# Two joined transformer blocks on one core: the seams between matmul stages rebuilt

### What does this kernel compute?

```python
# first block
h = rms_norm(x) * (1.0 + sc1) + sh1
u, v, z, xbc, dt_raw, gate_a, gate_b = split(h @ w_in)
y_a = sgu_branch(u, v, ...)                 # (512, 1024)
y_b = ssd_branch(z, xbc, dt_raw, ...)       # (512, 2048)
mixed = sigmoid(gate_a) * (y_a @ w_branch_gm) + sigmoid(gate_b) * (y_b @ w_branch_ssm)
x = x + g1 * (mixed @ w_out)
h2 = rms_norm(x) * (1.0 + sc2) + sh2
x = x + g2 * (square(relu(h2 @ w_ff1)) @ w_ff2)
x = rms_norm(x, final_norm_w)
# second block
h = rmsnorm(x, norm_gain_2)
z = h @ w_in_2
...                                         # pooling branch, rwkv7 recurrence with low-rank decay
x = x + y @ w_out_2
return rmsnorm(x, final_gain_2)

def rms_norm(x, w):
    return x * rsqrt(mean(x * x, axis=-1) + 1e-6) * w
```

### Which lines change?

Five pieces:

- Gates to `ba`: ScalarE copies the high part of each block of `YA` as soon as the last gate tile has used that block of `Hh`, and VectorE splits it at once; the splits of `R2` for the next projection are spread over the `ba` tiles.
- `sums`: seven of the eight squares go through the vector sum; the last square is summed over partitions by matmuls of its own into the same bank. `spread`: four matmuls of a broadcast column against the identity instead of a diagonal matrix.
- The two norms after `f2` take one root: `r = sqrt((s1 * 1e-6 + s2) / D + 1e-12)`.
- `gemm_two`: two weight tiles in turn at each channel block, for `f1` 0 and 1 and for `lr`, `k` 0. The steps of `k` 0 then follow without matmuls between them; TensorE's pieces of `prep(0)` move from steps 4, 6, 13 to 12, 14, 21; `head_sums(("hv", 0))` stays at step 31. `rwkv(0)` starts 7 steps later.
- `keep_busy`: matmuls whose result nobody reads, between the parts of the two norms.

```diff
-        gemm(("lr", 0), Hh, Hl, B_H3)
+        gemm_two((("lr", 0), ("k2", 0)), Hh, Hl, B_H3)
...
-                gemm((n + "2", m), Hh, Hl, None, ALL)
+                if (n, m) == ("k", 0):
+                    for _ in ALL:
+                        step()
+                else:
+                    gemm((n + "2", m), Hh, Hl, None, ALL)
...
+        def gemm_two(names, xh, xl, base):
+            for name in names:
+                pe.wait_ge(*ring[name][1:])
+                pe.wait_ge(s_whi, last_tile(name))
+                pe.wait_ge(s_wlo, last_tile(name))
+            for k in range(KT):
+                pe.wait_ge(s_hi, base + k + 1)
+                for i, name in enumerate(names):
+                    bank, s = ring[name][0], tile0[name] % 3
+                    pe.matmul(bank[:, :], whi[s][:, k, :], xh[:, k, :], start=k == 0, stop=False)
+                    if i == 0:
+                        pe.wait_ge(s_lo, base + k + 1)
+                    pe.matmul(bank[:, :], whi[s][:, k, :], xl[:, k, :], start=False, stop=False)
+                    last = pe.matmul(bank[:, :], wlo[s][:, k, :], xh[:, k, :], start=False, stop=k == KT - 1)
...
+        def keep_busy(n):
+            for _ in range(n):
+                pe.matmul(h4(BK[4][:, :]), identb[:, :], identb[:, :].unsqueeze(1).to_broadcast([P, 4, P]),
+                          start=True, stop=True)
...
-        def sums(n, src, sq, ac):
+        def sums(n, src, ac):
             bank, fs, fv = ring[("sums", n)]
             pe.wait_ge(fs, fv)
-            pe.wait_ge(s_sq, sq)
             pe.wait_ge(s_acc, ac)
             for c in range(NC):
-                ms = pe.matmul(bank[:, c:c + 1], src[:, c * 128:(c + 1) * 128], ones[:, 0:1], start=True, stop=True)
+                pe.matmul(bank[:, c:c + 1], src[:, c * 128:(c + 1) * 128], ones[:, 0:1], start=c == 0, stop=False,
+                          skip_group_check=True)
+
+        def sums_last(n, src, sq):
+            bank = ring[("sums", n)][0]
+            pe.wait_ge(s_sq, sq)
+            for c in range(NC):
+                ms = pe.matmul(bank[:, c:c + 1], src[:, c * 128:(c + 1) * 128], ones[:, 0:1], start=False, stop=True,
+                               skip_group_check=True)
             ms.then_inc(s_sums, 1)
...
-            pe.matmul(bank[:, :], ones[:, :], src[:, :], start=True, stop=True).then_inc(s_spread, 1)
+            for c in range(NC):
+                ms = pe.matmul(bank[:, c * 128:(c + 1) * 128], small[:, at + c:at + c + 1].to_broadcast([P, P]), ident[:, :],
+                               start=True, stop=True)
+            ms.then_inc(s_spread, 1)
...
+        sums(0, acc, 6)
+        pe.wait_ge(s_sgq, 8)
+        keep_busy(2)
+        sums_last(0, tmp[1], 8)
+        keep_busy(3)
+        spread(0, 24)
+        keep_busy(6)
...
         def prep(f):
-            late = 4 if f == 0 else 0
+            late = 12 if f == 0 else 0
...
-                if s == 13:
+                if s == (13 if f else 21):
                     pe.wait_ge(s_kq, f + 1)
...
+                if (kind, m) == ("gb", 7):
+
+                    for k in range(KT):
+                        act.wait_ge(s_hfree, k + 1) if k < 7 else act.wait_ge(s_tile, last_tile((kind, m)))
+                        act.wait_ge(s_ya, k + 1)
+                        act.activation(Hh[:, k, :], YA[:, k, :], ACTF.Copy).then_inc(s_hi, 1)
...
-                if f == 0 and s in (1, 3, 4, 5, 34, 35, 36, 37):
-                    x_scaled((1, 3, 4, 5, 34, 35, 36, 37).index(s))
+                if f == 0 and 34 <= s < 38:
+                    x_scaled(s - 34)
+                if f == 1 and s in (0, 1, 5, 6):
+                    x_scaled(4 + (0, 1, 5, 6).index(s))
```

More of the change, by code:

```diff
@@ L31 @@
 K7 = (0, 1, 2, 4, 5, 6, 3)
+REST = 7
 def build_program(nc, A, out, blocks):
@@ L72, in build_program @@
     rb = sb("rb", [P, T])
-    EPS, GEPS, warm = small[:, 0:1], small[:, 1:2], small[:, 60:61]
+    EPS, GEPS, EPS2, warm = small[:, 0:1], small[:, 1:2], small[:, 2:3], small[:, 60:61]
     YB, = region(0, ("YB", [P, 16, T]))
@@ L242, in build_program @@
     s_xt, s_sq, s_acc, s_sums, s_sqrt, s_rstd = (sem(n) for n in ("s_xt", "s_sq", "s_acc", "s_sums", "s_sqrt", "s_rstd"))
-    s_diag, s_spread, s_nb = sem("s_diag"), sem("s_spread"), sem("s_nb")
+    s_spread, s_nb, s_hfree = sem("s_spread"), sem("s_nb"), sem("s_h_free")
     s_relu, s_f2 = sem("s_relu"), sem("s_relu2")
@@ L310, in build_program @@
             turn(("f2", 8 * f + m), s_xt, 8 + 8 * f + m + 1)
[L311 to L314, removed]
+    turn(("sums", 1), s_sqrt, 3, 1)
+    turn(("sums", 2), s_x2, 1, 2)
+    turn(("spread", 1), s_nb, 16, 2)
+    turn(("spread", 2), s_xr, 1, 1)
     padn, shiftn, nt2 = {("lr", 0): 1}, {("lr", 0): 1}, 0
@@ L538, in drain, with gemm @@
                 pass
-        def gemm(name, xh, xl, base=None, at=(), order=None):
+        def gemm(name, xh, xl, base=None, at=(), order=None, free=False):
             bank, fs, fv = ring[name]
@@ L560, in gemm @@
                         last.then_inc(s_tile, 1)
+                    elif free:
+                        last.then_inc(s_hfree, 1)
                     if k in at:
@@ L563, in gemm @@
             return bank
+        def gemm_two(names, xh, xl, base):
[12 more added lines that the diff above has]
+                    last = pe.matmul(bank[:, :], wlo[s][:, k, :], xh[:, k, :], start=False, stop=k == KT - 1)
+                    if k == KT - 1:
+                        last.then_inc(s_tile, 1)
+        def keep_busy(n):
+            for _ in range(n):
+                pe.matmul(h4(BK[4][:, :]), identb[:, :], identb[:, :].unsqueeze(1).to_broadcast([P, 4, P]),
+                          start=True, stop=True)
         pe.wait_ge(s_const, 2)
@@ L790, in pe_program @@
         for q, (kind, m) in enumerate(MODS):
-            gemm((kind, m), Hh, Hl, B_YA if kind == "ba" else None)
+            gemm((kind, m), Hh, Hl, B_YA if kind == "ba" else None, free=(kind, m) == ("gb", 7))
             if kind == "u" and m > 0 or (kind, m) == ("ga", 0):
@@ L807, in pe_program, with spread @@
             gemm(("wo", m), R2h, R2l, B_MX)
-        def sums(n, src, sq, ac):
+        def sums(n, src, ac):
             bank, fs, fv = ring[("sums", n)]
             pe.wait_ge(fs, fv)
-            pe.wait_ge(s_sq, sq)
             pe.wait_ge(s_acc, ac)
             for c in range(NC):
-                ms = pe.matmul(bank[:, c:c + 1], src[:, c * 128:(c + 1) * 128], ones[:, 0:1], start=True, stop=True)
+                pe.matmul(bank[:, c:c + 1], src[:, c * 128:(c + 1) * 128], ones[:, 0:1], start=c == 0, stop=False,
[6 more added lines that the diff above has]
+                               skip_group_check=True)
             ms.then_inc(s_sums, 1)
-        def spread(n, src):
+        def spread(n, at):
             bank, fs, fv = ring[("spread", n)]
             pe.wait_ge(fs, fv)
-            pe.wait_ge(s_diag, n + 1)
-            pe.matmul(bank[:, :], ones[:, :], src[:, :], start=True, stop=True).then_inc(s_spread, 1)
-        sums(0, acc, 8, 7)
-        spread(0, rb)
+            pe.wait_ge(s_rstd, (1, 3, 4)[n])
+            for c in range(NC):
[9 more added lines that the diff above has]
+        keep_busy(6)
         for f in range(2):
-            for m in range(16):
+            if f == 0:
+                gemm_two((("f1", 0), ("f1", 1)), Hh, Hl, B_H2)
+            for m in range(2 - 2 * f, 16):
                 gemm(("f1", 16 * f + m), Hh, Hl, B_H2)
@@ L831, in pe_program @@
                 gemm(("f2", 8 * f + m), YBh, YBl, B_FF + 16 * f)
-        sums(1, acc, 24, 20)
-        sums(2, rb, 24, 21)
+        sums(1, acc, 17)
+        sums(2, rb, 18)
+        keep_busy(1)
+        sums_last(1, tmp[0], 23)
+        keep_busy(2)
+        sums_last(2, tmp[1], 24)
+        keep_busy(3)
         bd = Z["bd"]
-        spread(1, acc)
-        spread(2, rb)
+        spread(1, 28)
+        spread(2, 24)
+        keep_busy(4)
         def low_rank(f, q, name):
@@ L903, in natural @@
                 ms.then_inc(s_nt, 1)
+            for i in range(REST if f == 0 else 0):
+                yield
             pe.wait_ge(s_rec, f + 1)
@@ L1078, in pe_program @@
         gemm(("o7", 7), Hh, Hl)
-        sums(3, acc, 32, 28)
+        bank, fs, fv = ring[("sums", 3)]
+        pe.wait_ge(fs, fv)
+        pe.wait_ge(s_sq, 32)
+        pe.wait_ge(s_acc, 25)
+        for c in range(NC):
+            ms = pe.matmul(bank[:, c:c + 1], acc[:, c * 128:(c + 1) * 128], ones[:, 0:1], start=True, stop=True)
+        ms.then_inc(s_sums, 1)
         pe.wait_ge(s_xg, 8)
@@ L1331, in act_program @@
                 act.activation(G[:, m, :], bank[:, :], ACTF.Sigmoid).then_inc(s_gate, 1)
-        act.wait_ge(s_tile, last_tile(("gb", 7)))
         for m in range(KT):
[L1334 to L1338, removed]
+            slot(("ba", m))
+            if m == 0:
+                act.wait_ge(s_lo, B_YA + 8)
+                act.wait_ge(s_sg, 8)
             act.wait_ge(s_yn, m + 1)
```

(55 more changed lines are left out.)

### What does the profiler show before the change?

How to read it: one execution, slowest core, us unless ns; L and a number is a source line. 1 busy time by engine, 2 the same in 40 slices (tenths; PEclk the granted TensorE clock), 3 DMA queues, 4 the chain that set the end, 5 groups by cost and what they waited for, 6 DMA issues and landing times.

```text
span 1545.9 us, 25397 instructions
## 1 busy us (share of the span) xinstructions
PE 1468.4 (95%) x10113; PEld 1154.8 (75%) x10113; DVE 875.1 (57%) x1222; ACT 636.5 (41%) x980; POOL 191.0 (12%) x230
## 2 busy tenths in 40 slices
PE   5899999999999999899998999999998999999996
PEld 2687777777788878688876888888885676766675
DVE  3577777776635754654546442344347765655745
ACT  3564445444555422332234431233324445353433
POOL 0000000000017788630005000000000000000000
PEclk9899999999999999899998999999998999999998
DMA  9332222223245565443332333333332212111111
GB/s 304 82 96 68 69 72 74 75 69 82 68 121 152 155 172 164 126 119 96 95 96 66 98 96 96 95 96 95 97 112 65 56 43 56 43 42 40 49 40 55
DMA packets 263403, 142.87 MB, mean 92 GB/s; under 512 B 4805, under 2 KB 261882, under 8 KB 263290
## 3 DMA queue, kind: packets, MB, share of 16 engines
q1 hardware_dynamic: 263290, 141.26, 32.2%
HBM read 139.14 MB, written 2.10 MB: 91 GB/s over the span
## 4 chain that ended last, share of the span: by engine, by line
PE 85%; DVE 7%; ACT 4%; issue 3%; DMA 0%; SPq 0%; DVEq 0%; ACTq 0%
PE PS L555 24%; PE PS L557 23%; PE PS L556 23%; PE PS L698 1%; DVE Hl L1647 1%; DVE Ww L2248 1%; PE PS L960 1%; PE PS L944 1%; PE PS L662 1%; PE PS L703 1%; DVE macc L1669 1%; PE PS L682 1%; DVE wlo L1635 1%; PE PS L952 1%; PE PS L849 1%
## 5 line engine op out<-in xcount | busy, mean ns | idle before, releaser
L555 PE MATMUL PS<-Hh,whi 128*128 128x512 f32 x1290 | 545.1, 423 | 18.6 <-DVE wlo L1635 3.7
L557 PE MATMUL PS<-Hh,wlo 128*128 128x512 f32 x1290 | 507.9, 394 | 0.0
L556 PE MATMUL PS<-Hl,whi 128*128 128x512 f32 x1290 | 507.3, 393 | 0.0
L1635 DVE TENSOR_TENSOR wlo<-raw,whi 128x1024 fp32r<-128x1024 f32 (+2 forms) x211 | 273.3, 1295 | 106.2 <-ACT whi L1107 104.9
L555 PEld LDWEIGHTS PS<-Hh,whi 128*128 128x128 f32 x1290 | 244.8, 190 | 92.1 <-issue 30.9
L557 PEld LDWEIGHTS PS<-Hh,wlo 128*128 128x128 f32 x1290 | 244.6, 190 | 53.4
L1107 ACT ACTIVATE whi<-raw 128x1024 fp32r<-128x1024 f32 (+2 forms) x211 | 221.5, 1051 | 151.4 <-PE PS L557 151.3
L556 PEld LDWEIGHTS PS<-Hl,whi 128*128 128x128 f32 x1290 | 245.5, 190 | 47.7 <-issue 6.6
L453 POOL TENSOR_TENSOR mbuf<-mbuf,cact 128x1024 f32<-128x1024 f32 x32 | 62.2, 1942 | 468.1 <-DMA mbuf<-in_w_mod_dram 468.1
L555 PE MATMUL PS<-YBh,whi 128*128 128x512 f32 x256 | 99.6, 389 | 0.0
L556 PE MATMUL PS<-YBl,whi 128*128 128x512 f32 x256 | 99.6, 389 | 0.0
(11 more groups left out here) (401 smaller groups left out, 1721.7 us busy)
## 6 DMA issues: line engine op xcount, KB each, us to landing
raw<-in_w_in_dram SPq DMA_DIRECT2D x106, 512.0 KB, 4.0
raw<-in_w_ff_dram SPq DMA_DIRECT2D x64, 512.0 KB, 4.1
mbuf<-in_w_mod_dram SPq DMA_DIRECT2D x32, 512.0 KB, 4.0
wm<-in_w_mod_dram SPq DMA_DIRECT2D x8, 1024.0 KB, 11.9
raw<-in_w_branch_ssm_dram SPq DMA_DIRECT2D x16, 512.0 KB, 4.2
raw<-in_w_out_dram SPq DMA_DIRECT2D x10, 512.0 KB, 4.1
raw<-in_w_branch_gm_dram SPq DMA_DIRECT2D x8, 512.0 KB, 4.1
raw<-in_w_out_dram SPq DMA_DIRECT2D x6, 448.0 KB, 3.8
```

The costliest lines, as they stand in the source:

```text
L555: pe.matmul(bank[:, :], whi[s][:, k, :], xh[:, kk, :], start=kk == 0, stop=False)
L556: pe.matmul(bank[:, :], whi[s][:, k, :], xl[:, kk, :], start=False, stop=False)
L557: last = pe.matmul(bank[:, :], wlo[s][:, k, :], xh[:, kk, :], start=False, stop=t == end - 1 and k == (order or range(kt))[-1])
L1635: v.tensor_tensor(wlo[s][:, 0:kt, :], raw[s][:, 0:kt, :], whi[s][:, 0:kt, :].bitcast(F32), ALU.subtract).then_inc(s_wlo, 1)
```

### How fast was the old version?

| what | value |
|---|---|
| time, median of 3 runs | 1546.25 us (1546.24 to 1548.23) |
| time of the profiled execution | 1547.16 us, span 1545.9 us |
| TensorE (PE) busy | 1468.4 us, 95% |
| VectorE (DVE) busy | 875.1 us, 57% |
| ScalarE (ACT) busy | 636.5 us, 41% |
| GpSimd (POOL) busy | 191.0 us, 12% |
| chain that ended last | PE 85%, DVE 7%, ACT 4%, issue 3% |

### What happened to the run time?

Change in run time: -0.33%.

| kernel | median, us | runs | ratio to before, 95% interval |
|---|---|---|---|
| before | 1547.24 (1545.32 to 1550.43) | 6 | |
| changed | 1542.79 (1540.17 to 1544.12) | 6 | 0.9967 (0.9952 to 0.9981) |

The account below looks back on a forecast made before the run. The prediction took TensorE to bound the kernel, with only its gaps at the seams and the half clock after them to be won. Terms 8 + 7 - 1.5 gave 13.5 to 14.5 us less: 1532 us, range 1526.5 to 1538.

Parts of the forecast that it names:

- what the second block gives back: `f2` to the second block: pairing's paper gain is lost to a longer TensorE wait at `hv`; net 1 to 2 us lost.
- The seam from the gates to `ba`: Gates to `ba`: block-by-block splits remove the first gap and its low clock, spread `R2` splits the other; 8 us gained.
- The seam from `wo` to `f1`: `wo` to `f1`: first matmul starts about 4 us earlier and two tiles end near 824.5 instead of 832; 7 us gained.
- the case against: Whole kernel: `keep_busy` fails, two-tile stages run at 1.2 GHz, stall and later `rwkv(0)` cost 10 us each; 1551 us; slower 0.02.

### Why was the prediction wrong?

Forecast were 1532 us, range 1526.5 to 1538; measured were 1542.79 us. The direction holds. Of the three terms one was right, one 2.4 us too large, and the third, what the second block gives back, was put at 1 to 2 us lost and was near 9; that is the step that failed.

**The main cause.** By the two profiles the change wins nearly 13 us at the seams of the first block and loses 8.7 us at the start of the second block. The cause is the two-tile start of the second block, `lr` and the first `k` tile in turn, and a smaller part is the delay of `rwkv(0)`, the recurrence of the first head pair. With both undone, the kernel took 1533.72 us, 0.9903 of before. With the two-tile start alone undone it took 1536.54 us, against 1542.79 for the change: 6.3 us are the pair, with the side work of TensorE that was moved along with it. With the delay alone undone it took 1540.61 us: 2.2 us.

**The seam from the gates to `ba`, counted at 8 us: 5.6 us.** The step was that splits made block by block under the last gate tile remove the first gap (2.45 us idle, with a low clock behind it), and spreading the later splits removes the second. The second gap, of 2.1 us near 635, went. The first did not go entirely: 2.1 us of idle time near 622 and a clock of 0.71 from 625 to 630 remained. The term was sized as if the splits would keep up. They took a median of 1.22 us where they take 0.68 elsewhere, and the slow ones are just those that began while GpSimd worked: 0.94 to 2.38 us, against 0.68 us for the two behind its last instruction. The kernel before shows the same (1.20 to 1.93 us, then five of 0.68 us). No run takes GpSimd's work away, so the cause rests on these two traces. The Trainium skill, page "SBUF — State Buffer", section "SBUF: two separate sides", says that a VectorE operation with two inputs in SBUF and a GpSimd operation that reads SBUF exclude each other for the whole instruction; these splits read two tiles of SBUF, and their spread from 0.68 to 2.38 us agrees with it. The clock was chance in part: in the profiled executions of three of the kernels of the experiments (without the delay of `rwkv(0)`, with `lr` and `k` 0 one after the other, and with both undone), with the same code at this seam and 1.7 to 2.1 us idle from 620 to 625, it stayed at 1.00, and the stretch from the scan to `b2` took 1.1 us less than in the changed kernel.

**The seam from `wo` to `f1`, counted at 7 us: 7.1 us.** The step was that the first matmul starts about 4 us earlier and that two tiles at the pace of the splits end about 17.4 us after the last `wo` result. It started 3.6 us earlier and they ended 17.8 us after it. By the runs, 4.3 us hang on the pair (with `f1` 0 and 1 one after the other the kernel took 1547.06 us). The busy matmuls held the clock at 1.00 here in the changed kernel, but without them, in the kernel with both parts of the second block undone, the stretch from `b2` over this norm to `f2` was only 1.3 us longer.

**The start of the second block, forecast as 1 to 2 us lost.** The forecast was that the pair puts TensorE a tile (5.5 us) further ahead, that `hv`, a sum over heads that waits for a VectorE chain hanging on `lr`, comes about 1 us earlier because `lr` ends about 1 us earlier, and that TensorE's wait at `hv` therefore grows from 1.71 to about 7 us. The wait was 7.12 us, and that this fits is luck. Counted from the first `f2` matmul, TensorE came to `hv` 1.5 us earlier and not 6.5, and `hv` came 4.0 us later (313.6 us against 309.7) and not 1 earlier; 1.5 and 4.0 add up to about the same growth. What failed is the step that `hv` follows the end of `lr` at the old distance and `lr` ends earlier. In turn with `k` 0, the last block of `lr` came 0.6 us later than before and `hv` 32.6 us behind it, where it was 29.3 us. With `lr` alone, and all else of the change kept but the moved side work, the profile shows what was forecast: the last block comes 1.0 us earlier, `hv` 29.3 us behind it. The two traces, paired and single, show why:

- In turn, the first tile of a pair is done only when the second nearly is: the last block of `lr` starts 1.5 us later than alone. `dw`, the first thing that hangs on `lr`, stands 2.4 us later than with `lr` alone (1180.95 against 1178.59), behind the same norm; the rest comes from its later place in TensorE's order, as its input was ready by 1179.4.
- The tile of `k` 0 is now done together with `lr`, but ScalarE empties its bank (the buffer in which TensorE sums up a tile) only after its work for the low-rank matmuls. The tile `v` 0 has to wait 2.00 us for that bank, and some eight matmuls behind it run at half clock, 0.43 us apart instead of 0.23. TensorE works in program order, so the sum `hk` behind them is held up as well: 4.9 us later than single, though its input was ready by 1190.8, 2.6 us before it. From `hk` hangs the VectorE chain that `hv` waits for. The same wait and half clock also use up the tile that TensorE was ahead.
- Behind the 7.12 us the clock is at half, and `hv` with its next matmuls loses another 1.5 us.

Together 6.4 us at the next landmark, and 6.3 us in the medians. That it is the chain and not the idle time at `hv` itself is shown by the run with `hv` six steps later: the wait fell from 7.12 to 2.82 us, `hv` stood at the same time, and the kernel gained only 2.3 us. Not tried was a pair with ScalarE emptying the bank of `k` 0 earlier, or with the side work at other steps; so how much of the 6.3 us lies in the order of the tiles and how much in these places is told by the traces alone.

**The delay of `rwkv(0)`, named only in the case against.** It was not in the sum. The gate of head pair 1 keeps its bank until the group norm of `rwkv(0)` is done, and `rwkv(0)` now ends later; TensorE waits 3.73 us for that bank, where it waited 0.87 us before, at half clock afterwards. My expectation of that experiment, 5 us, was too high as well: 2.2 us, as the undelayed order has short waits of its own.

**The case against.** The forecast was that the kernel gets slower only if the busy matmuls fail to hold the clock, the two-tile stages run at half clock, and the longer stall and the later `rwkv(0)` cost 10 us each. In the changed kernel the clock was 1.00 at the `f1` norm and 0.66 for 5 us at the next. In the kernel with both parts undone it was 0.76 from 805 to 810 us, at the `f1` norm. The two-tile stages ran at full clock, so the feared loss did not come from there.

### What carries over to other kernels?

Two tiles in turn at each channel are worth their work only where the first tile's result is not awaited: at `f1` the pair gained 4.3 us, at `lr`, where a chain across three engines hangs on the first tile, it cost 6.3 us. When work is pulled ahead of a wait in an in-order queue, ask whether the end of the wait moves; if not, the work pulled ahead comes back as idle time, and as a lower clock behind it. And look for banks: a tile that is finished early still holds its bank until its reader's turn, which may make another tile wait, as here by 2.0 and 3.7 us. Last, when a forecast wait comes out right, check both of its ends: here the 7 us came out although each end was 5 us off.

### What did the hardware show?

Waits of about 2 us do not always bring the clock down. In both profiled executions TensorE waits 2.19 us at the same place in head pair 3. In the kernel before, the matmuls soon spread to 0.43 us apart:

```profile
1439.99 0.47 PE L555 MATMUL PS<-Hh,whi 128*128 128x512 f32 x1 [2.19 <-DVE wlo L1635]
...
1441.76 0.63 PE L555 MATMUL PS<-Hh,whi 128*128 128x512 f32 x1
1442.19 0.63 PE L556 MATMUL PS<-Hl,whi 128*128 128x512 f32 x1
```

In the changed one they stay 0.23 us apart:

```profile
1435.22 0.47 PE L556 MATMUL PS<-Hh,whi 128*128 128x512 f32 x1 [2.19 <-DVE wlo L1706]
...
1436.67 0.39 PE L556 MATMUL PS<-Hh,whi 128*128 128x512 f32 x1
1436.89 0.39 PE L557 MATMUL PS<-Hl,whi 128*128 128x512 f32 x1
```

Of the other profiled executions, the kernels with `hv` later, with both parts undone and with `f1` 0 and 1 one after the other also had a clock of 0.97 from 1400 to 1450 us; those without the delay, with single tiles and without busy matmuls had 1.00. From the wait to `rwkv(3)` it makes 1.6 us (8.13 us against 6.52), a third of the effect of the whole change.

The same goes for the 2.00 us wait for the bank of `k` 0. In the kernel with `f1` 0 and 1 one after the other it is there too, but the matmuls behind it stay 0.23 us apart:

```profile
1193.93 0.50 PE L556 MATMUL PS<-Hh,whi 128*128 128x512 f32 x1 [2.00 <-ACT pad L1491]
1194.26 0.40 PE L557 MATMUL PS<-Hl,whi 128*128 128x512 f32 x1
1194.50 0.40 PE L558 MATMUL PS<-Hh,wlo 128*128 128x512 f32 x1
```

There `hk` comes 10.9 us behind `dw`, against 12.5 us in the changed kernel and 9.9 us with `lr` alone. So of the 2.6 us by which the bank held up `hk`, 1.6 us are the half clock.

One profile against one profile can mislead by that much. The profiled execution of the changed kernel was 2.2 us faster than its median and that of before lay at its median, which makes up the difference between 6.6 us by the spans and 4.5 us by the medians; where in the kernel the slower executions lose it, no trace here shows. The Trainium skill, page "TensorE: Matmul & The Clock Gate", section "HAM oscillation — how this bites in real kernels", describes how waits between short groups of matmuls put the clock down again and again; the 3.73 and 7.12 us waits here, each with half clock behind it, agree.
